# A hybrid decoder layer: projection and prompt attention merged into one streamed stage, groups merged through DRAM

## The diff under test

Projection and prompt attention become one stage of slots. A slot of TensorE takes the scores of one attention unit, the turns of the unit before, one or more pieces of projection, that unit's values, and the turns of a projected block. There are 80 units of four heads by 128 queries: two of branch A per block, and one for each block of each group. Rotated q, k and v live in small rings. Scores now have the queries on the partitions; VectorE takes the row maximum, ScalarE's exponentials subtract it as a bias, and the probabilities are turned on TensorE. Values carry a column of ones, so one matmul gives output and denominator (65 columns). The last addition of the rotation, with the cast, moves to GpSimd. x is cast by its DMA and turned as the stream goes. The results of branch B (three groups, each 2048 x 264 in f32) go to DRAM, are read back in sample attention, and are merged there by their maxima and denominators. The first sample keys are loaded during the new stage. The lines taken out are those of `qkv` and `attn_prompt` above.

```diff
-        qkv(K)
-        attn_prompt(K)
+        front(K)
...
+        K.o_scr = nc.dram_tensor("o_scr", [3, SEQ, 264], F32).ap()
...
+    for b in range(4):
+        job("N", b)
+    job("SN", 0)
+    job("SD4", 0)
+    job("SD16", 0)
+    for b in range(4, 8):
+        job("N", b)
+    for r_ in range(16):
+        job("D16", r_)
+    for s in range(8):
+        job("D4", s)
+    for t in (2, 3):
+        for b in range(4 * t, 4 * t + 4):
+            job("N", b)
+        for s in range(4 * t, 4 * t + 4):
+            job("D4", s)
...
+    for j in range(NJB + 2):
+        us = jobs[j - 2]["units"] if 0 <= j - 2 < NJB else []
+        ps = list(range(len(jobs[j]["pieces"]))) if j < NJB else []
+        rs = [("R", j - 1, q) for q in range(len(jobs[j - 1]["R"]))] if 1 <= j <= NJB else []
+        xs = [("X", q, 0) for q in x_at.get(j, [])]
+        n = max(len(us), 1)
+        if len(us) <= 1 and len(ps) == 3:
+            n = 3
+        sl = [dict(unit=None, pieces=[], extras=[]) for _ in range(n)]
+        for q, u in enumerate(us):
+            sl[q]["unit"] = len(units)
+            units.append(u)
+        for q in ps:
+            sl[min(q, n - 1)]["pieces"].append((j, q))
+        for q, e in enumerate(rs):
+            sl[max(0, n - len(rs) + q)]["extras"].append(e)
+        for q, e in enumerate(xs):
+            sl[min(q, n - 1)]["extras"].append(e)
+        slots.extend(sl)
...
+            add_use(("P", k, 0), "S" if units[k][0] == "G0" else "V")
+            add_use(("O", k, 0), "V")
+        for e in sl["extras"]:
+            add_use(e, "S")
...
+            load_x(0)
+            load_w(0)
+            load_x(1)
+            load_w(1)
+            load_x(2)
+            load_w(2)
+            pool.memset(VN[:, :, :, :], 1.0)
+            pool.memset(V4[:, :, :, :], 1.0)
+            pool.memset(V16[:, :, :, :], 1.0).then_inc(o_one, 1)
+            load_x(3)
+            load_x(4)
+            load_w(3)
+            load_w(4)
...
+                if (18, 0) in sl["pieces"]:
+                    pool.dma_start(out=K.KA[:, :, :], in_=I["ca"].rearrange("n m c -> m n c")[:, :, 0:128]).then_inc(K.d_ka, 16)
+                    pool.dma_start(out=K.K0[:, :, :], in_=I["cb1"].rearrange("n m c -> m n c")[:, :, 0:256]).then_inc(K.d_k0, 16)
+                    for q in range(8):
+                        pool.dma_start(out=K.Kd[q][:, :, :], in_=I["cb2"][q].rearrange("(m r) c -> m r c", r=4)[:, 0:4, 0:256]).then_inc(K.d_kd[q], 16)
...
+                    pool.tensor_tensor(out=Rb[j % 3][0:n, 0, c0:c0 + nr], in0=tA[r % 2][0:n, 0, 0:nr], in1=tB[r % 2][0:n, 0, 0:nr], op=ADD).then_inc(o_rb, 1)
...
+            def piece(j, q):
+                jb = jobs[j]
+                n, (c0, nn, nr) = jb["n"], jb["pieces"][q]
+                t_done(pe, ("X", xorder.index(jb["xn"]), 0))
+                pe.wait_ge(d_W[jb["dW"][q]], 16)
+                if before[(j, q)] is not None:
+                    b = before[(j, q)]
+                    if b in rope_at:
+                        pe.wait_ge(v_rp, rope_at[b] + 1)
+                    if b in v_at:
+                        pe.wait_ge(a_v, v_at[b])
+                for kc in range(8):
+                    ins = pe.matmul(bank(piece_at[(j, q)] % 2, nn, 0, 0, n), jb["x"](kc), jb["W"][:, kc, c0:c0 + nn], start=(kc == 0), stop=(kc == 7))
+                ins.then_inc(p_m, 1)
+            def scores(k):
+                w = width(k)
...
+                for j in u_jobs(k):
+                    for q in range(len(jobs[j]["R"])):
+                        t_done(pe, ("R", j, q))
+                if k >= NSB:
+                    pe.wait_ge(a_ex, k - NSB + 1)
+                for jh in range(2):
+                    pe.matmul(bank(s_bank(k, jh), 2 * w), idb[:, :], MQ[:, 0, 0:w].unsqueeze(1).to_broadcast([128, 2, w]), start=True, stop=True)
+                for c in range(2):
+                    for wh in range(w // 128):
+                        for jh in range(2):
+                            p0 = 64 * jh
+                            ins = pe.matmul(bank(s_bank(k, jh), 128, c * w + wh * 128), qk(k, c, None)[p0:p0 + 64, :], qk(k, c, wh)[p0:p0 + 64, :],
+                                            start=False, stop=True, skip_group_check=True)
+                ins.then_inc(p_S, 1)
+            def turn_p(k):
+                u, w = use[("P", k, 0)], width(k)
+                pe.wait_ge(a_ex, k + 1)
+                t_free(pe, u)
+                for s in range(4 * w // 128):
+                    ins = pe.transpose(bank_bf(6 + u % 2)[:, s * 128:(s + 1) * 128], P[k % 2][:, 0, s * 128:(s + 1) * 128], idb[:, :])
+                ins.then_inc(p_T, 1)
+            def values(k):
+                u, nw = use[("O", k, 0)], width(k) // 128
+                t_done(pe, ("P", k, 0))
+                for j in u_jobs(k):
+                    pe.wait_ge(a_v, v_at[(j, len(jobs[j]["pieces"]) - 1)])
+                t_free(pe, u)
+                for c in range(2):
+                    for jh in range(2):
+                        for wh in range(nw):
+                            ins = pe.matmul(bank(6 + u % 2, 65, (2 * c + jh) * 65), PT[k % 2][:, (jh * 2 + c) * nw + wh, :], val(k, c, jh, wh),
+                                            start=(wh == 0), stop=(wh == nw - 1))
+                ins.then_inc(p_T, 1)
...
+            for sl in slots:
+                if sl["unit"] is not None:
+                    scores(sl["unit"])
+                if sl["prev"] is not None:
+                    turn_p(sl["prev"])
+                for j, q in sl["pieces"]:
+                    piece(j, q)
+                if sl["prev"] is not None:
+                    values(sl["prev"])
+                for kind, a, q in sl["extras"]:
+                    if kind == "X":
+                        turn_x(a)
+                    elif kind == "R":
+                        turn_r(a, q)
+                    else:
+                        turn_o(a)
...
+            def largest(k):
+                w = width(k)
+                kind, i, cp = units[k]
+                S = PS[:, s_bank(k, 0) * 512:s_bank(k, 0) * 512 + 1024].rearrange("p (j x) -> p j x", j=2)[:, :, 0:2 * w].rearrange("p j (c s) -> p j c s", c=2)
+                m4 = mx[:, 0, :].rearrange("p (j c) -> p j c", j=2)
+                dve.wait_ge(p_S, k + 1)
...
+                dve.tensor_reduce(out=m4, in_=S, axis=AX.X, op=ALU.max, negate=True).then_inc(v_mx, 1)
+                dve.wait_ge(v_mx, k + 1)
+                if kind == "A":
+                    x = n_a[k]
+                    sk = lambda t: t[:, 0, :].rearrange("p (j c) -> p j c", j=2)[:, :, 2 * cp:2 * cp + 2]
...
+                    dve.scalar_tensor_tensor(out=nmA[x % 2][:, 0, :].rearrange("p (j c) -> p j c", j=2), in0=m4, scalar=SCALE, in1=sk(nsink), op0=MUL, op1=ALU.min).then_inc(v_nm, 1)
...
+                    dve.tensor_tensor(out=es[x % 2][:, 0, :].rearrange("p (j c) -> p j c", j=2), in0=nmA[x % 2][:, 0, :].rearrange("p (j c) -> p j c", j=2), in1=sk(sink), op=ADD).then_inc(v_ei, 1)
+                else:
+                    q = n_b[k]
...
+                    dve.tensor_scalar(out=Os[q % 4][:, 0, 260:264], in0=mx[:, 0, :], scalar1=SCALE, scalar2=None, op0=MUL).then_inc(v_nm, 1)
...
+            def empty_p(k):
+                ns = 4 * width(k) // 128
+                dve.wait_ge(p_T, use[("P", k, 0)] + 1)
+                dve.tensor_copy(out=PT[k % 2][:, 0:ns, :], in_=t_bank(("P", k, 0)).rearrange("p (a b) -> p a b", b=128)[:, 0:ns, :]).then_inc(v_T, 1)
...
+            def rotate(j, q):
...
+                dve.wait_ge(p_m, piece_at[(j, q)] + 1)
...
+                dve.tensor_tensor(out=Av, in0=pv, in1=cos4, op=MUL)
+                dve.scalar_tensor_tensor(out=Bv[:, :, 0, :], in0=pv[:, :, 1, :], scalar=-1.0, in1=sin3, op0=MUL, op1=MUL)
+                dve.tensor_tensor(out=Bv[:, :, 1, :], in0=pv[:, :, 0, :], in1=sin3, op=MUL).then_inc(v_rp, 1)
+            def empty_o(k):
...
+                u = use[("O", k, 0)]
+                o = bank(6 + u % 2, 260).rearrange("p (h d) -> p h d", d=65)
+                dve.wait_ge(p_T, u + 1)
+                if kind == "A":
+                    x = n_a[k]
...
+                    dve.tensor_tensor(out=dn[:, 0, :].rearrange("p (c j) -> p c j", c=2), in0=o[:, :, 64].rearrange("p (c j) -> p c j", c=2),
+                                      in1=es[x % 2][:, 0, :].rearrange("p (j c) -> p c j", j=2), op=ADD).then_inc(v_dn, 1)
...
+                    dve.reciprocal(out=dn[:, 0, :], in_=dn[:, 0, :]).then_inc(v_dn, 1)
...
+                    dve.tensor_tensor(out=On[i % 2][:, 2 * cp:2 * cp + 2, :].rearrange("p c (j d) -> p (c j) d", j=2), in0=o[:, :, 0:64],
+                                      in1=dn[:, 0, :].unsqueeze(2).to_broadcast([128, 4, 64]), op=MUL).then_inc(v_T, 1)
+                else:
+                    dve.tensor_copy(out=Os[n_b[k] % 4][:, 0, 0:260], in_=bank(6 + u % 2, 260)).then_inc(v_T, 1)
...
+            for sl in slots:
```

(228 more changed lines are left out.)

657 lines of the change are left out of this document (310 added, 347 removed).

## What the kernel has to compute

```python
# D_MODEL=1024, SEQ=2048, HEAD_DIM=64, BLK=128, D_FF=2816, SCALE=HEAD_DIM**-0.5
# A: 8 query heads, 2 kv heads, window 128, sinks. B: B_DIL = ((128,1),(512,4),(2048,16)), 4 heads each
def _sink_softmax(s, sink):
    m = jnp.maximum(jnp.max(s, axis=-1, keepdims=True), sink)
    e = jnp.exp(s - m)
    return e / (jnp.sum(e, axis=-1, keepdims=True) + jnp.exp(sink - m))
def _softmax_lse(s):
    m = jnp.max(s, axis=-1, keepdims=True)
    e = jnp.exp(s - m)
    den = jnp.sum(e, axis=-1, keepdims=True)
    return e / den, (m + jnp.log(den))[..., 0]
def _prompt_mixer(x, w_in, sink_a, w_br_a, w_br_b, w_o):
    qa, ka, va, qb, kb, vb, ga, gb = _project(x, w_in)          # one projection
    qa, ka, qb, kb = _rope(qa, pos), _rope(ka, pos), _rope(qb, pos), _rope(kb, pos)
    s = _band_scores(qa..., ka, A_WINDOW)       # a block of 128 queries reads its own and the previous 128 keys
    oa = _band_values(_sink_softmax(s, sink), va)
    for g, (win, dil) in enumerate(B_DIL):
        qg, kg, vg = (_stride_split(z[:, :, hs], dil) for z in (qb, kb, vb))
        p, lse = _softmax_lse(_band_scores(qg[:, :, :, None], kg, win // dil))
        outs.append(_stride_merge(_band_values(p, vg)[:, :, :, 0], n, dil)); lses.append(...)
    ob = _combine_groups(outs, lses)            # weights: softmax of the three lse
    return _merge(oa, ob, ga, gb, w_br_a, w_br_b, w_o)
# _sample_mixer: the same for 4 new tokens per sample sequence, keys and values mostly from the caches
# then x = LN(ALPHA*x + mix), gated ConvFFN, LN
```

## The kernel as it stood

| | |
|---|---|
| Median time (range of 3) | 1607.36 us (1600.07 to 1691.68) |
| Profiled execution | 1597.75 us, span 1596.2 us on its slowest core |
| TensorE busy in the span | 1258.8 us (79%) |
| VectorE busy | 729.9 us (46%) |
| ScalarE busy | 623.4 us (39%) |
| GpSimd busy | 274.7 us (17%) |
| DMA moved | 107.12 MB |

### One profiled run, no edit

The page is one execution under the profiler, slowest core; times in us unless marked ns, Lnnn a source line. Parts: engine busy times, 40 slices in busy tenths (PEclk is TensorE's granted clock), DMA queues, the critical chain, the costliest instruction groups (busy, mean ns, idle before and its releaser), DMA issues. The chain is left out here.

```text
span 1596.2 us, 23123 instructions; the slowest of 8 cores (1584.7 to 1596.2 us)
## 1 busy us (share of the span) xinstructions
PE 1258.8 (79%) x7503; PEld 627.0 (39%) x7503; DVE 729.9 (46%) x1142; ACT 623.4 (39%) x1100; POOL 274.7 (17%) x413
## 2 busy tenths in 40 slices
PE   0399799799999466118777686945999999999997
PEld 0245367323454333113333333432444444444443
DVE  0267477457125493001424242432666666645655
ACT  1335466434543223012444444342555555532111
POOL 0000000000000535221242424243222211100000
PEclk9999899779555587558979797966999999999999
DMA  8500602100000899969211101015566544223332
GB/s 183 159 1 1 94 21 87 34 0 1 1 2 1 94 110 129 148 145 170 63 58 40 66 26 61 1 54 57 67 80 74 65 49 40 27 68 115 106 112 73
DMA packets 125784, 107.12 MB, mean 67 GB/s; under 512 B 54328, under 2 KB 111588, under 8 KB 125476
## 3 DMA queue, kind: packets, MB, share of 16 engines
q0 software_dynamic: 107408, 60.24, 28.1%
q1 hardware_dynamic: 17108, 41.21, 7.9%
q10 hardware_dynamic: 1152, 4.19, 0.9%
HBM read 133.42 MB, written 23.78 MB: 98 GB/s over the span
## 5 line engine op out<-in xcount | busy, mean ns | idle before, releaser
L1366 PE MATMUL psum<-arena 128*128 128x512 bf16 (+1 forms) x1760 | 315.6, 343 | 1.6 <-DMA arena<-wup 1.6
L1366 PEld LDWEIGHTS psum<-arena 128*128 128x128 bf16 x1760 | 148.4, 98 | 168.8 <-issue 3.3
L329 PE MATMUL psum<-arena 128*128 128x512 bf16 (+2 forms) x944 | 189.5, 357 | 12.3 <-DMA arena<-wD 11.4
L1383 PE MATMUL psum<-arena 128*128 128x512 bf16 (+1 forms) x748 | 163.7, 382 | 4.3 <-DVE arena L1463 3.3
L329 PEld LDWEIGHTS psum<-arena 128*128 128x128 bf16 (+1 forms) x944 | 102.9, 116 | 86.0 <-issue 18.4
L1475 DVE SCALAR_TENSOR_TENSOR arena<-arena 128x512 f32<-128x512 f32 x88 | 66.2, 752 | 129.8 <-ACT arena L1438 118.3
L1189 DVE TENSOR_TENSOR arena<-psum,arena 128x512 f32<-128x512 f32 (+1 forms) x80 | 44.6, 594 | 166.9 <-PE psum L1087 156.3
L1383 PEld LDWEIGHTS psum<-arena 128*128 128x128 bf16 (+1 forms) x748 | 73.9, 99 | 93.2 <-issue 7.4
L1430 ACT COPY arena<-psum 128x512 f32<-128x512 f32 x88 | 51.6, 587 | 125.0 <-PE psum L1366 106.6
L1149 ACT ACTIVATE arena<-psum 128x512 f32<-128x512 f32 (+1 forms) x80 | 41.0, 523 | 118.6 <-PE psum L1079 77.3
L1079 PE MATMUL psum<-arena 128*128 128x512 bf16 (+1 forms) x320 | 71.4, 374 | 11.4 <-ACT arena L1133 7.4
(11 more groups left out here) (199 smaller groups left out, 1863.3 us busy)
## 6 DMA issues: line engine op xcount, KB each, us to landing
arena<-cb POOLq DMA_DIRECT2D x64, 256.0 KB, 12.0
arena<-xp SPq DMA_DIRECT2D x24, 512.0 KB, 5.1
arena<-wup POOLq DMA_DIRECT2D x44, 256.0 KB, 5.4
h_scr<-arena POOLq DMA_DIRECT2D x16, 512.0 KB, 2.9
arena<-h_scr SPq DMA_DIRECT2D x16, 512.0 KB, 4.1
y_p<-arena SPq DMA_DIRECT2D x16, 512.0 KB, 2.9
arena<-wdn POOLq DMA_DIRECT2D x11, 512.0 KB, 7.6
cb_p<-arena SPq DMA_DIRECT2D x42, 128.0 KB, 1.8
```

The source lines that it names most:

```text
L329: ins = pe.matmul(bank(3 * (j % 2) + g, n, 0, 0, jb["ntok"]), jb["x"](kc), Wb[:, kc, jb["c0"] + cc:jb["c0"] + cc + n], start=(kc == 0), st ...
L1366: ins = pe.matmul(bank(2 * (c % 4) + part, TT_), wu[j % 3][:, kc, part * 128:(part + 1) * 128], hTv[:, kc, t0:t0 + TT_], start=(kc == 0), ...
L1383: ins = pe.matmul(bank(b0 + hf, 512, 0, 0, n), gT[:, j, s0:s0 + n], Wd[:, j, hf * 512:(hf + 1) * 512], start=(j == 0), stop=(j == NJ - 1))
```

## On the chip

The edit cost 2.6% of the run time.

The kernel took 1646.47 us (median). A few executions, in which one die ran slower than the other, are left out of the ratios but not of the medians. Its ratio to the kernel before is 1.0259, 95% interval 1.0196 to 1.0322: about 41 us slower, where 1527 us and a gain were forecast. The profiled execution has a span of 1641.0 us, 44.8 us more than the one of before.

A forecast was written before the change was run, and what follows sets the result against it. The prediction took the merged stage as bound by TensorE (345 us) with VectorE about as heavy (320), plus 15%: about 400 us. 1607 - 75 (merged stage) - 5 (sample stage) = 1527 us, range 1470 to 1605.

The forecast's parts named there:

- 15% for friction and clock: Merged stage: allowance on 345 us because TensorE and VectorE must interlock in every slot through two shared banks; about 400 us.
- TensorE's work: Merged stage: projection's 206 us plus attention's about 141 us at full clock, about 345 us together.
- The single prices: VectorE operations: rotation 1.52 us, maximum over 1,024 scores about 1.2, emptying a bank of turned P 0.69, small link 0.165.
- VectorE's sum: Merged stage: normal blocks 190 us, plus dilated jobs, sample jobs and x; about 320 us, as heavy as TensorE.
- the forecast end: Merged stage: ends near 455 us instead of 530, 75 us gained.
- The prefetch inside the stream: Sample stage: prefetched keys save something there, counted within the 5 us gained.
- The strongest rival: Merged stage granted clock 0.64 throughout: 540 us, ending near 595, kernel about 1,665 us; slower given 0.09.
- The start: Stream starts once four blocks of x and the weights are in, at 55 us instead of 86.
- Sample attention: Sample stage: prefetched keys and removed reciprocals save, 6.5 MB of group results read back over saturated DMA; 5 us gained.

The follow-up runs named there:

- the three edits together: Units one job later, maximum over 8 scores and mask loaded early, all on the changed kernel; ratio 0.9723 to the kernel before, median 1610.28 us.

## Afterwards

### Why the prediction was wrong

**Outcome and main cause.** The changed kernel is 2.6% slower because the merged stage ends at 573 us, where prompt attention ended at 530. The largest single cause is a ring of waits: each slot ends with the turn of a block's q and k and the next begins with scores of that same block, so TensorE waits for ScalarE's copy out of PSUM, 71.7 us in total, 58.1 of them in 43 short waits of this kind. With the units one job later and nothing else changed that wait was gone, the stage ended at 519 us, and the kernel took 0.9945 (0.9925 to 0.9966) of the time of the kernel before, instead of 1.0259 (1.0196 to 1.0322). This one distance is worth about 50 us, more than the whole loss.

**The step that failed: 15% for friction and clock.** The prediction added up TensorE's work in the merged stage, 345 us at full clock, found VectorE's about as large (320), and put 15% on top for interlock and clock together: 400 us, from 55 to 455. The measured stage is 114 us longer. TensorE's work was nearly right: it was busy for 370 us at a mean granted clock of 0.89, so the clock took 25 of the 55 us set aside. The single prices were right too, as 1.22 us for a maximum over 1,024 scores; VectorE's sum was too high (busy 279 us). The idle time was the error: TensorE stood 144 of 514 us, where the sum left about 30 beside the clock. The prediction had the slot's program and all durations, and could have laid out one slot: last copy of one, scores, maximum, exponentials, turn, copy, values. It used sums of busy time instead, which bound a stage from below and say nothing about a ring. In the kernel before, the turn of a block's q and k came two jobs behind its projection and no attention read it in the next slot; there TensorE was busy for 193 of 206 us.

**What was behind the ring.** Of the 118 us between the forecast end (455) and the measured one (573), one job more of distance takes back 54. With the maximum taken over 8 scores and the mask loaded early as well, the stage ended at 479: 40 us more. Alone on the changed kernel the cheap maximum took off only 18 us, though VectorE shed 60 us of work. This looks like a limit that shows its price only once the one in front is gone, but TensorE's idle time fell by nearly the same in both cases, 16 us alone and 18 on top. Most of the rest of the 40 is a shorter busy time (359 to 338 us) at a granted clock of 0.96 instead of 0.91. The wait that is left is that for VectorE's copy of turned P ahead of the values (58.0 us with the units one job later, 32.5 with the cheap maximum on top). Putting that copy ahead of the maximum, with the same work, cut the wait to 19.3 us and made the kernel 15 us slower, because TensorE then waited 31.2 us for the exponentials. That a unit's chain through VectorE and ScalarE is too long for its slot fits this, but no run shows it alone. Of the last 24 us (479 against 455), 13.7 are two long waits in the stretch where the first sample keys are loaded.

**The prefetch inside the stream.** The prediction counted only what loading sample keys early would save later. In the stream it has a price: from 255 to 299 us the DMA share is 0.91, stores of projected keys and values land after up to 8.7 us instead of 2.0, ScalarE and GpSimd stand for their buffers, and TensorE stands 6.3 and 7.3 us behind them. In all six kernels with the merged stage there are two such long waits in this stretch, 11 to 16 us together, with the units at either distance. No run leaves the prefetch out, so that it is the cause is read from the trace and not tested.

The Trainium skill, Perfetto Trace Analysis, section Roofline, says that a kernel is bound by latency, by stalls and dependencies, where matmul and memory utilization are both low. The trace agrees in part: in the merged stage the DMA share is low, 0.19, but TensorE is busy for 370 of 514 us, which is not low. The rule points to stalls and does not find this one; the list of waits did.

**The clock was not the cause.** The strongest rival in the prediction was that the merged stage would be granted 0.64, the mean of attention before, between the two levels of 1.2 and 2.4 GHz. It was granted 0.89, and TensorE's busy time for about the same work fell from 414 us to 370 and 10 ahead of the window. With the three edits together the clock was 0.96 and TensorE idle for 82 us. But the clock does not simply follow the idle time: with some 110 us idle (VectorE's copy ahead of the maximum) it was 0.88, with 128 (cheap maximum alone) 0.90. What sets it in this stage stays open.

**The start.** The stream was to start at 55 us; it starts at 59, so that term was right. Its visible reason, a mask that arrives at 57 us, was not the limit: loading it first left the time as it was (1.0282 of before), because the next block of x comes at 61 us, issued behind the second set of weights.

**Sample attention.** 5 us were to be gained there; it takes 188 us instead of 182. The wait for the first keys (13.3 us) is gone, but TensorE now waits 13.6 us for the queries that GpSimd prepares, where it was 6.8, and 14.8 for the group merge on VectorE, which is new there; it waits 38.3 for values, instead of 46.7. The removed wait seems to have covered part of the others. No run here isolates this term.

**ScalarE's narrow exponentials.** Row maxima as a bias turn two exponentials of 512 columns (597 ns each in the kernel before) into four of 256 (476 ns each), 1.57 us per unit in the timeline instead of 1.25. The prediction left this out; it is 0.3 us more in each windowed unit, and no run prices it. The Trainium skill, ScalarE: Activation LUTs, section Rules for kernel authors, budgets about 0.3 us per ACTIVATE with a bias pointer plus 0.83 ns per element, an estimate of 0.51 us for 256 columns; the trace has 0.476, and the measured duration is used.

### What to carry to other kernels

When stages are merged into slots, walk one slot from the last product of one to the first use in the next, engine by engine, before trusting sums of busy time: a product that is made last in a slot and read first in the next puts a copy on the path every time, and one more job of distance, here for about 4 KB more of buffers in each partition, may be worth more than the merge. If no engine is full and the idle time lies in many short waits between the same two lines (43 of them here, 1.35 us each in the mean), look for such a ring, and look at the longest ones by themselves: here two of 6 and 7 us stood behind stores that were late while a prefetch filled the DMA engines. Measure a second edit on top of the first as well as alone, since the two can differ (40 and 18 us here), and then split the saving into idle and busy time before calling it a hidden limit: here the idle time gave 18 and 16 us, and the rest went mostly with the clock.

### What was not expected

A reordering that starts the awaited copy earlier made the kernel slower (1.004 against 0.9945 of before): VectorE then stands 77.3 us for the turns of P ahead of that copy, and the maximum behind it is late. Removing a 17.05 us wait at the start saved nothing, because a wait of 13.06 us for the next load stood right behind it. And where a prefetch for the next stage runs, TensorE stood twice, for 13.6 us, behind late stores of projected keys and values; by the trace the prefetch holds them up, though no run leaves it out.
